# Unsplit query chunks and convolution products on VectorE in a hybrid decoder layer on eight cores

## The chip, the cores and the metric

One Trainium2 chip, all 8 cores. Each core runs the same program on its own rows; nothing is exchanged. The metric is the device time in microseconds (us) of the slowest core. The engines of a core are named as in the profile: PE (TensorE), ACT (ScalarE), DVE (VectorE), POOL (GpSimd), SP (SyncE, which here only issues transfers).

## The reference

One layer with two parallel branches, then a squared-ReLU MLP; 512 prompt positions and eight single decoding steps, model width 1024, everything in float32:

```python
xn = rmsnorm(x, norm1_g)
q, k, v, glu, gates = split(xn @ w_in)          # 3 x 1536, 2048, 2048 columns
q = rmsnorm(q, q_norm_g); k = rmsnorm(k, k_norm_g)      # per head of 64, 3 groups x 8 heads
u = glu_a * sigmoid(glu_b)
c = causal_dwconv(u, conv_w) + conv_b            # depthwise, 31 taps, per channel
c = silu(layernorm(c, conv_ln_g, conv_ln_b)) @ w_conv_out
a = combined(dilated window attention of 3 groups) @ w_attn_out
h = x + (sigmoid(g_a) * a + sigmoid(g_c) * c) @ w_o
y = h + square(relu(rmsnorm(h) @ w_ff1)) @ w_ff2
```

The updated key, value and convolution caches are outputs too; most of their rows are copies of the input caches.

## The kernel before, in words

A core owns 64 prompt rows of one parity and one decoding row (65 rows), and computes keys and values of 256 prompt positions for them. All weights stream once, in 76 chunks of 128 x 2048 floats (1.05 MB). The list `ORDER` fixes their order by hand, and index c of a chunk in it is the clock of the whole program:

- 0 to 20: 8 GLU chunks, 6 query chunks Q, KV 0 to 4 and the two halves of gate 0, interleaved (0 to 4 GLU, 5 GLU 5, 6 Q, 7 GLU 6, 8 Q, 9 GLU 7, 10 Q, 11 KV 0, 12 Q, 13 KV 1, 14 Q, 15 KV 2, 16 Q, 17 KV 3, 18 gate, 19 KV 4, 20 gate)
- 21 to 27: KV 5 to 11; 28 to 33: gates 1 to 3; 34, 35 ATTN; 36 to 39 CONV; 40 to 43 MERGE (`w_o`); 44 to 75 the MLP

**Weights.** SP loads chunk c into one of four raw buffers (a fifth joins at c = 21, a sixth at 31, `RAW_MORE`; the fifth lies where the convolution products were and waits for the eighth `conv_sum`). GLU chunks are multiplied from the raw buffer in plain fp32 (L524), and `chunk_done` frees the buffer. All others are split: ACT writes `w_high` (fp32r, L732), DVE `w_low` = raw - high (L936), and PE makes three fp32r products (L539/540/544 with 258 columns for KV, L571/572/576 with 512 columns for the row chunks); `low_done` frees the raw buffer. Behind the load of each of the chunks 4 to 32 SP issues one of 29 cache copies, 256 KB each in the main, from device memory to device memory (L479).

**Order on an engine.** PE runs chunk c, with the short jobs of `AMID[c]` in its middle and those of `BEHIND[c]` after it (transposes, means by a matmul with ones, attention scores). ACT and DVE loop over e: `jobs(e)` once chunk e is done, then the split of chunk e + 3 (ACT) or e + 2 (DVE), then `later(e)`. Short jobs share two auxiliary PSUM banks: the n-th waits until the result of the one two before it was read. After the last query chunk (e = `Q_NORM_AT`), `later` scales the queries, and the jobs `q_t` transpose them into `q_blk`, which DVE copies (L1004). `k_mean` j is the job in the middle of the chunk behind KV j.

**Convolution.** POOL multiplies per channel tile the 64 windows by the taps (L1192, two instructions, 1024 and 960 elements), alternating two buffers; DVE sums them (L1137) at the places of `CONV_SUM_AT`. The norm's mean and variance are matmuls with ones over eight tiles each (L623), behind KV 7 and KV 9.

```python
CONV_SUM_AT = [4, 5, 7, 8, 9, 11, 12, 13]
RAW_MORE = (21, 31)
...
                if COPY_AT <= c < COPY_AT + len(copies):
                    dst, src = copies[c - COPY_AT]
                    sp.dma_start(dst, src).then_inc(copied, 16)
```

## Time and profile before

| what | value |
|---|---|
| median of 3 runs | 347.28 us (346.16 to 359.97) |
| the profiled execution | 340.82 us |
| its span, slowest core (core 0) | 339.0 us |
| spans of the eight cores | 334.8 to 339.0 us |
| mean granted clock of TensorE | 0.980 to 0.995 of full |
| PE, DVE, ACT, POOL busy in the span | 91%, 73%, 60%, 21% |
| moved by transfers | 92.67 MB, 273 GB/s on average |

All rows come from the one profiled execution and its slowest core; they are about 2% below the median of the runs. A row of a group of instructions gives their number, the time that they cover together and the mean duration of one; matmuls overlap, so their spacing is read from the chain, not from the mean.

### The profile page before, as it was taken

How to read it: one execution, taken by the hardware profiler on the slowest of the kernel's cores; microseconds unless marked ns; L12 is line 12 of the kernel's file. 1: busy time of each engine (PE TensorE's matmuls, PEld its weight loads, DVE VectorE, ACT ScalarE, POOL GpSimd, SP SyncE). 2: the span in 40 equal slices, each digit the busy share in tenths (PEclk: the TensorE clock that was granted, in tenths of full speed). 3: DMA queues.
4: the chain of work that ended last, by engine and by line, in shares of the span. 5: the costliest groups of instructions: out<-in, count | busy, mean ns of one | idle time of the engine just before them, and what ended most of it. 6: DMA issues, size and time to landing. Idle time of an engine off the chain costs nothing.

```text
span 339.0 us, 4757 instructions; the slowest of 8 cores (334.8 to 339.0 us)
## 1 busy us (share of the span) xinstructions
PE 309.1 (91%) x1839; PEld 234.2 (69%) x1839; DVE 249.1 (73%) x217; ACT 202.4 (60%) x237; POOL 71.3 (21%) x49
## 2 busy tenths in 40 slices
PE   0897869987669999999999999999999999999996
PEld 0787757876658889999998767556556655555543
DVE  1575798897798966428157666999788898787775
ACT  3233433633666646645546767787679977776761
POOL 2003177999592500200220200000000000000000
PEclk9999997999799999999999999999999999999999
...
GB/s 128 321 331 311 300 262 300 222 268 271 291 271 234 264 235 287 275 197 329 144 258 262 147 221 276 259 300 328 354 323 329 339 338 360 337 342 347 342 198 33
DMA packets 16481, 92.67 MB, mean 273 GB/s; under 512 B 2278, under 2 KB 4647, under 8 KB 6474
## 3 DMA queue, kind: packets, MB, share of 16 engines
...
q10 hardware_dynamic: 1102, 1.76, 2.5%
q0 software_dynamic: 512, 1.13, 1.0%
...
## 4 chain that ended last, share of the span: by engine, by line
PE 60%; DMA 17%; DVE 12%; issue 4%; ACT 3%; SPq 3%; ACTq 1%; DVEq 0%
DMA w_raw<-weights 13%; PE ps L576 10%; PE ps L571 9%; PE ps L572 9%; DVE w_low L936 8%; PE ps L544 6%; PE ps L539 5%; PE ps L540 5%; PE ps L524 4%; DMA xn<-xt 4%; PE ps L631 2%; PE ps L693 2%; DVE xn L955 1%; PE ps L610 1%; ACT w_high L732 1%
## 5 line engine op out<-in xcount | busy, mean ns | idle before, releaser
L936 DVE TENSOR_TENSOR w_low<-w_raw,w_high 128x2048 fp32r<-128x2048 f32 x50 | 125.2, 2508 | 8.5 <-ACT w_high L732 5.8
L732 ACT ACTIVATE w_high<-w_raw 128x2048 fp32r<-128x2048 f32 x50 | 95.5, 1912 | 29.3 <-DMA w_raw<-weights 23.4
L1192 POOL TENSOR_TENSOR prod<-u,par 128x1024 f32<-128x1024 f32 (+1 forms) x16 | 47.7, 3016 | 39.9 <-DVE u L961 28.4
L539 PE MATMUL ps<-x_high,w_high 128*128 128x258 f32 x192 | 49.6, 294 | 2.9 <-ACT q_sq L754 2.9
L540 PE MATMUL ps<-x_low,w_high 128*128 128x258 f32 x192 | 48.3, 288 | 0.0
L539 PEld LDWEIGHTS ps<-x_high,w_high 128*128 128x128 f32 x192 | 37.0, 193 | 3.7 <-ACT q_sq L754 3.2
L540 PEld LDWEIGHTS ps<-x_low,w_high 128*128 128x128 f32 x192 | 37.2, 194 | 0.3
L524 PE MATMUL ps<-xn,w_raw 128*128 128x158 f32 x224 | 32.8, 304 | 2.3 <-ACT glu_sig L768 1.2
L524 PEld LDWEIGHTS ps<-xn,w_raw 128*128 128x128 f32 x224 | 31.1, 191 | 3.7 <-issue 3.0
L544 PE MATMUL ps<-x_high,w_low 128*128 128x258 f32 x192 | 27.6, 287 | 3.7 <-DVE w_low L936 3.7
L544 PEld LDWEIGHTS ps<-x_high,w_low 128*128 128x128 f32 x192 | 25.3, 193 | 4.1 <-DVE w_low L936 4.1
L571 PE MATMUL ps<-w_high,h_high 128*65 128x512 f32 x64 | 25.5, 398 | 0.5 <-DVE h_low L940 0.5
L571 PE MATMUL ps<-w_high,hid_high 128*65 128x512 f32 x64 | 25.2, 394 | 0.1
L572 PE MATMUL ps<-w_high,h_low 128*65 128x512 f32 x64 | 25.2, 393 | 0.0
L572 PE MATMUL ps<-w_high,hid_low 128*65 128x512 f32 x64 | 25.2, 393 | 0.0
L936 DVE TENSOR_TENSOR w_low<-w_raw_products,w_high 128x2048 fp32r<-128x2048 f32 x10 | 22.9, 2288 | 1.8 <-ACT w_high L732 1.4
L571 PE MATMUL ps<-w_high,x_high 128*65 128x512 f32 x56 | 22.9, 410 | 0.0
L572 PE MATMUL ps<-w_high,x_low 128*65 128x512 f32 x56 | 22.0, 394 | 0.0
L732 ACT ACTIVATE w_high<-w_raw_products 128x2048 fp32r<-128x2048 f32 x10 | 19.1, 1913 | 3.1 <-DMA w_raw_products<-weights 1.7
L790 ACT ACTIVATE sq<-ps 128x258 f32<-128x258 f32 x12 | 4.6, 385 | 25.9 <-PE ps L544 25.9
L936 DVE TENSOR_TENSOR w_low<-w_raw_x_low,w_high 128x2048 fp32r<-128x2048 f32 x8 | 18.3, 2282 | 2.0 <-PE ps L576 2.0
L736 ACT ACTIVATE rstd<-ps,stat 128x258 f32<-128x258 f32 x14 | 6.6, 474 | 20.0 <-PE ps L610 13.1
...
## 6 DMA issues: line engine op xcount, KB each, us to landing
w_raw<-weights SPq DMA_DIRECT2D x57, 1024.0 KB, 10.5
...
```

Source lines behind the costliest of these rows:

```text
L524: mm = pe.matmul(acc(GLU, n, tile)[:, 0:GLU_N], w[:, k, tile, :], x, start=k == 0, stop=k == KT - 1)
L539: pe.matmul(out, w_high[:, k, tile, :], x_high[:, x_set, k, :], start=k == 0, stop=False)
L540: pe.matmul(out, w_high[:, k, tile, :], x_low[:, x_set, k, :], start=False, stop=False)
L544: mm = pe.matmul(out, w_low[:, k, tile, :], x_high[:, x_set, k, :], start=False, stop=k == KT - 1)
L571: pe.matmul(out, rows_high[:, k0 + k, :], w_high[:, k, :], start=first and k == 0, stop=False)
L572: pe.matmul(out, rows_low[:, k0 + k, :], w_high[:, k, :], start=False, stop=False)
L576: mm = pe.matmul(out, rows_high[:, k0 + k, :], w_low[:, k, :], start=False, stop=last and k == 3)
L631: mm = pe.matmul(out[:, 0:P], v_tok[:, i % 2, n // 2, n % 2, :], probs_t[:, n * P:(n + 1) * P], start=n == 0, stop=n == 2 * G - 1)
L693: mm = pe.matmul(scores_ps[:, g * KEYS:(g + 1) * KEYS], q_blk[:, g, p, :], k_feat[:, p % 2, g, 0:KEYS], start=True, stop=True)
L732: act.activation(high[s % HIGH][:, :], raw[b][:, :], ACT.Copy).then_inc(high_done, 1)
L936: dve.tensor_tensor(low[s % LOW][:, :], raw[RAW_BUFFER[c][0]][:, :], high[s % HIGH][:, :].bitcast(F32), ALU.subtract).then_inc(low_done, 1)
L1192: pool.tensor_tensor(prods[n % 2][:, :, t0:t0 + taps], windows(u[:, n, u0:u0 + OWN], taps), by_tap, ALU.mult).then_inc(prod_done, 1)
```

## The change

- The six query chunks are no longer split: PE multiplies the 65 columns of `xn` with the raw weights in plain fp32 (`q_chunk`), and the chunk's end frees the raw buffer. Query chunks move one place forward: 5 Q, 6 Q, 7 GLU 5, 8 Q, 9 GLU 6, 10 Q, 11 GLU 7, 12 Q, 13 KV 0, 14 Q, 15 KV 1, 16 gate, 17 KV 2, 18 gate, 19 KV 3, 20 KV 4. From 21 to 33 the order is as before.
- The convolution products move from POOL to DVE, right ahead of their sum, with one product buffer. The eighth stands at e = 14. ACT no longer waits for `conv_sum` before `v_feat` of KV 2.
- DVE sums the eight tiles for mean and variance (`c_sum`), so that each is one matmul with ones.
- CONV chunks come before ATTN; gating and merging on DVE follow.
- No copy is issued behind chunks 4 to 7 and 15, one behind 8 to 14, two behind 16 to 26. The fifth raw buffer joins at chunk 19.

```diff
@@ -75,13 +75,11 @@
...
 ORDER = [(GLU, n, 0) for n in range(5)]
-_between = [(Q, 0, 0), (Q, 0, 1), (Q, 1, 0), (Q, 1, 1), (Q, 2, 0), (Q, 2, 1), (GATE, 0, 0), (GATE, 0, 1)]
-for _n in range(5, KT):
-    ORDER += [(GLU, _n, 0)] + _between[_n - 5:_n - 4]
-for _j in range(PAIRS * G):
-    ORDER += [(KV, _j, 0)] + _between[_j + 3:_j + 4]
+ORDER += [(Q, 0, 0), (Q, 0, 1), (GLU, 5, 0), (Q, 1, 0), (GLU, 6, 0), (Q, 1, 1), (GLU, 7, 0), (Q, 2, 0), (KV, 0, 0), (Q, 2, 1)]
+ORDER += [(KV, 1, 0), (GATE, 0, 0), (KV, 2, 0), (GATE, 0, 1)]
+ORDER += [(KV, _j, 0) for _j in range(3, PAIRS * G)]
 ORDER += [(GATE, n, half) for n in range(1, 4) for half in range(2)]
-ORDER += [(ATTN, 0, 0), (ATTN, 1, 0), (CONV, 0, 0), (CONV, 0, 1), (CONV, 1, 0), (CONV, 1, 1)]
@@ -92,7 +90,7 @@
...
-SPLIT_INDEX = [sum(kind != GLU for kind, _, _ in ORDER[:c]) for c in range(CHUNKS)]
+SPLIT_INDEX = [sum(kind not in (GLU, Q) for kind, _, _ in ORDER[:c]) for c in range(CHUNKS)]
@@ -123,7 +121,7 @@
...
-CONV_MEAN_AT, CONV_VAR_AT, CONV_ACT_AT = KV_AT[7], KV_AT[9], KV_END + 4
+CONV_MEAN_AT, CONV_VAR_AT, CONV_ACT_AT = KV_AT[7], KV_AT[9], KV_END + 3
@@ -137,7 +135,7 @@
...
-MERGED_T_AT = (AT[CONV, 1, 0], AT[MERGE, 0, 0])
+MERGED_T_AT = (AT[CONV, 1, 1], AT[MERGE, 0, 0])
@@ -157,15 +155,16 @@
...
-COPY_AT = 4
-CONV_SUM_AT = [4, 5, 7, 8, 9, 11, 12, 13]
+COPIES_BEHIND = {c: 1 for c in range(8, 15)}
+COPIES_BEHIND.update({c: 2 for c in range(16, 27)})
+CONV_SUM_AT = [4, 5, 6, 8, 9, 10, 12, 14]
...
-RAW_MORE = (21, 31)
+RAW_MORE = (19, 31)
@@ -186,7 +185,7 @@
...
 def is_split(c):
-    return ORDER[c][0] != GLU
+    return ORDER[c][0] not in (GLU, Q)
@@ -474,9 +471,11 @@
...
-                if COPY_AT <= c < COPY_AT + len(copies):
-                    dst, src = copies[c - COPY_AT]
+                for _ in range(COPIES_BEHIND.get(c, 0)):
+                    dst, src = copies[sent]
                     sp.dma_start(dst, src).then_inc(copied, 16)
+                    sent += 1
+            assert sent == len(copies)
@@ -547,8 +546,24 @@
...
             x_own_high, x_own_low = (x[:, 1, :, OWN_AT:OWN_AT + ROWS] for x in (x_high, x_low))
-            operands = {Q: (x_own_high, x_own_low), CONV: (c_high, c_low), GATE: (x_own_high, x_own_low),
+            operands = {CONV: (c_high, c_low), GATE: (x_own_high, x_own_low),
                         ATTN: (attn_high, attn_low), MERGE: (m_high, m_low), FF1: (h_high, h_low), FF2: (hid_high, hid_low)}
+
+            def q_chunk(c, n, half):
+
+                b, fill, _ = RAW_BUFFER[c]
+                w = by_row(raw[b])
+                out, k0 = acc(Q, n)[0:ROWS, :], 4 * half
+                if half == 0:
+                    open_acc(Q, n)
+                pe.wait_ge(x_norm, 2 * KT)
+                pe.wait_ge(raw_full[b], 16 * fill)
+                for k in range(4):
+                    mm = pe.matmul(out, xn[:, 1, k0 + k, OWN_AT:OWN_AT + ROWS], w[:, k, :], start=half == 0 and k == 0,
+                                   stop=half == 1 and k == 3)
+                    if k == 1:
+                        amid(c)
+                mm.then_inc(chunk_done, 1)
             def row_chunk(c, kind, n, half):
@@ -617,11 +632,8 @@
...
-                    src, ready = (c_all, c_bias) if kind == "c_mean" else (c_sq, c_sq_done)
-                    pe.wait_ge(ready, 1)
-                    for k in range(KT):
-                        mm = pe.matmul(out[:, 0:LN_N], ones, src[:, k * ROWS:k * ROWS + LN_N], start=k == 0, stop=k == KT - 1)
-                    close_aux(job, mm)
+                    pe.wait_ge(c_sum_done, 1 if kind == "c_mean" else 2)
@@ -792,9 +806,6 @@
...
-                    if j == 2:
-
-                        act.wait_ge(conv_sum, KT)
                     act.activation(v_feat[:, p % 2, g, :], acc(KV, j, 1)[:, 0:XC], ACT.Copy).then_inc(v_done, 1)
@@ -1024,13 +1035,16 @@
...
+                if kind == CONV and half == 1:
+                    gate_conv(n)
                 if kind == ATTN:
                     dve.wait_ge(*gate_ready(0, n))
                     cols = slice(n * HALF, (n + 1) * HALF)
                     dve.tensor_tensor(a_tok[:, cols], acc(ATTN, n)[0:ROWS, :], gates[n][:, 0, :], ALU.mult).then_inc(a_gated, 1)
-                if kind == CONV and half == 1:
-                    gate_conv(n)
-                    merge(n)
+                    if n == 0:
+                        merge(0)
+                if e == AT[ATTN, 1, 0]:
@@ -1133,14 +1147,28 @@
...
                     t = CONV_SUM_AT.index(e)
+                    if t == 0:
+                        dve.wait_ge(par_in, 16)
+                    dve.wait_ge(u_done, t + 1)
+                    if t:
+                        dve.wait_ge(conv_sum, t)
+                    for t0, taps, u0 in ((0, EVEN_TAPS, ODD_N), (EVEN_TAPS, ODD_TAPS, 0)):
+                        by_tap = chan[:, t, t0:t0 + taps].unsqueeze(1).broadcast_to([P, OWN, taps])
+                        dve.tensor_tensor(prod[:, :, t0:t0 + taps], windows(u[:, t, u0:u0 + OWN], taps), by_tap,
+                                          ALU.mult).then_inc(prod_done, 1)
                     dve.wait_ge(prod_done, 2 * (t + 1))
-                    dve.tensor_reduce(c_tiles[:, t, 0:OWN], prods[t % 2][:, :, :], AX.X, ALU.add).then_inc(conv_sum, 1)
+                    dve.tensor_reduce(c_tiles[:, t, 0:OWN], prod[:, :, :], AX.X, ALU.add).then_inc(conv_sum, 1)
                 if e == S_CONV_AT:
                     dve.wait_ge(s_prod_done, 1)
                     dve.tensor_reduce(c_tiles[:, :, OWN:ROWS], s_prod[:, :, :], AX.X, ALU.add).then_inc(conv_sum, 1)
                     dve.wait_ge(conv_sum, KT + 1)
-                    dve.wait_ge(zero_done, 3)
+                    dve.wait_ge(zero_done, 2)
                     dve.tensor_tensor(c_tiles, c_tiles, over_rows(chan[:, :, C_BIAS], KT), ALU.add).then_inc(c_bias, 1)
+                    dve.wait_ge(c_bias, 1)
+                    dve.tensor_reduce(c_sum[:, 0, :], c_tiles.rearrange("p k c -> p c k"), AX.X, ALU.add).then_inc(c_sum_done, 1)
+                if e == CONV_MEAN_AT + 1:
+                    dve.wait_ge(c_sq_done, 1)
+                    dve.tensor_reduce(c_sum[:, 1, :], c_sq_tiles.rearrange("p k c -> p c k"), AX.X, ALU.add).then_inc(c_sum_done, 1)
@@ -1165,7 +1193,6 @@
@@ -1174,23 +1201,9 @@
...
             pool.wait_ge(par_in, 16)
-            for n in range(KT):
-
-                pool.wait_ge(u_done, n + 1)
-                if n == 1:
-
-                    pool.wait_ge(x_low_done, 1)
-                if n >= 2:
-                    pool.wait_ge(conv_sum, n - 1)
-                if n == KT - 1:
-
-                    pool.wait_ge(gain_in, 16)
-                    pool.tensor_scalar(gain_q[:, :], gain_q[:, :], -1.0 / E ** 0.5, None, ALU.mult).then_inc(gain_done, 1)
-                    query_gain(0)
-                for t0, taps, u0 in ((0, EVEN_TAPS, ODD_N), (EVEN_TAPS, ODD_TAPS, 0)):
-                    by_tap = chan[:, n, t0:t0 + taps].unsqueeze(1).broadcast_to([P, OWN, taps])
-                    pool.tensor_tensor(prods[n % 2][:, :, t0:t0 + taps], windows(u[:, n, u0:u0 + OWN], taps), by_tap,
-                                       ALU.mult).then_inc(prod_done, 1)
+            pool.wait_ge(gain_in, 16)
+            pool.tensor_scalar(gain_q[:, :], gain_q[:, :], -1.0 / E ** 0.5, None, ALU.mult).then_inc(gain_done, 1)
+            query_gain(0)
```

## Rows read from the trace of the kernel before

**Rows 1.** the page: its head, busy time by engine, PE's share in 40 slices

```profile
span 339.0 us, 4757 instructions; the slowest of 8 cores (334.8 to 339.0 us)
...
PE 309.1 (91%) x1839; PEld 234.2 (69%) x1839; DVE 249.1 (73%) x217; ACT 202.4 (60%) x237; POOL 71.3 (21%) x49
...
PE   0897869987669999999999999999999999999996
```

**Rows 2.** windows of the slowest core: us, busy us by engine, granted clock, DMA share, GB/s

```profile
35.00:134.60 99.60, 86.73 (x564) 73.76 (x563) 83.63 (x69) 51.44 (x64) 57.33 (x25) 0.97 0.93 266
67.00:93.00 26.00, 20.15 (x126) 17.14 (x125) 21.75 (x13) 12.24 (x15) 21.85 (x8) 0.93 0.99 275
129.00:184.00 55.00, 55.00 (x443) 53.79 (x443) 27.39 (x37) 29.91 (x51) 5.57 (x10) 1.00 0.89 253
242.00:318.00 76.00, 75.31 (x351) 44.67 (x352) 63.61 (x39) 60.70 (x56) 0.00 (x0) 1.00 1.00 340
```

**Rows 3.** waits of the core: engine, line, what it waited for, total, times, longest

```profile
ACT w_high L732 <- DMA w_raw<-weights: 23.4, 15, 4.8
...
PE ps L544 <- DVE w_low L936: 3.7, 2, 2.6
...
PE ps L539 <- ACT q_sq L754: 2.9, 1, 2.9
```

**Rows 4.** timeline of VectorE, 29 to 101 us: start, duration, instruction

```profile
30.69 7.15 DVE L955 SCALAR_TENSOR_TENSOR xn<-xn,gain,rstd 128x258 f32<-128x258 f32 x8
37.76 0.31 DVE L961 TENSOR_TENSOR u<-ps,glu_sig 128x158 f32<-128x158 f32 x1
...
86.85 0.48 DVE L1097 SCALAR_TENSOR_TENSOR k_feat<-ps,par,rstd 128x258 f32<-128x258 f32 x1 [3.35 <-ACT rstd L738]
...
94.30 6.39 DVE L936 TENSOR_TENSOR w_low<-w_raw,w_high 128x2048 fp32r<-128x2048 f32 x1
```

**Rows 5.** groups by line and shape, VectorE, 35 to 108 us: busy, mean ns

```profile
L936 DVE TENSOR_TENSOR w_low<-w_raw,w_high 128x2048 fp32r<-128x2048 f32 x10 | 33.7, 3382 | 0.9 <-ACT w_high L732 0.9
L1137 DVE TENSOR_REDUCE c_all<-prod 128x64 f32<-128x1984 f32 x8 | 17.7, 2207 | 0.4 <-POOL prod L1192 0.4
```

**Rows 6.** groups by line and shape, whole span

```profile
L1192 POOL TENSOR_TENSOR prod<-u,par 128x1024 f32<-128x1024 f32 x8 | 24.5, 3064 | 39.9 <-DVE u L961 28.4 <-DVE x_low L940 7.1 <-DVE c_all L1137 4.4
...
L948 DVE TENSOR_REDUCE sq<-x_sq 128x258 f32<-128x1032 f32 x4 | 7.6, 1926 | 2.4 <-ACT x_sq L747 2.4
...
L1143 DVE TENSOR_TENSOR c_all<-c_all,par 128x520 f32<-128x520 f32 x1 | 0.7, 699 | 0.0
```

**Rows 7.** groups by line, 242 to 318 us

```profile
L936 DVE TENSOR_TENSOR w_low<-w_raw,w_high 128x2048 fp32r<-128x2048 f32 x18 | 41.0, 2287 | 5.1 <-ACT w_high L732 4.9 <-PE ps L576 0.3
```

**Rows 8.** the chain that ended last, in order of time: start us, us, what

```profile
41.03 4.55 PE ps L524 x32
...
102.10 0.12 PE ps L540
...
105.09 0.23 PE ps L572
...
149.51 1.76 PE ps L623 x16
151.26 1.32 PE ps L693 x6
...
212.17 0.43 ACT attn_high L863
```

**Rows 9.** timeline of ScalarE, 133 to 136 us: the square behind chunk 21

```profile
134.68 0.39 ACT L790 ACTIVATE sq<-ps 128x258 f32<-128x258 f32 x1 [2.51 <-PE ps L544]
```

**Rows 10.** timeline of SyncE's queue, 67 to 107 us: issues of copies and of load 21

```profile
67.31 0.62 SPq L479 DMA_DIRECT2D v_copy<-cache_v  x1
...
92.64 0.62 SPq L479 DMA_DIRECT2D k_copy<-cache_k  x1
...
106.37 1.32 SPq L450 DMA_DIRECT2D w_raw_products<-weights  x1
```

More of the change, by code:

```diff
@@ L77 @@
 ORDER = [(GLU, n, 0) for n in range(5)]
-_between = [(Q, 0, 0), (Q, 0, 1), (Q, 1, 0), (Q, 1, 1), (Q, 2, 0), (Q, 2, 1), (GATE, 0, 0), (GATE, 0, 1)]
-for _n in range(5, KT):
-    ORDER += [(GLU, _n, 0)] + _between[_n - 5:_n - 4]
-for _j in range(PAIRS * G):
-    ORDER += [(KV, _j, 0)] + _between[_j + 3:_j + 4]
+ORDER += [(Q, 0, 0), (Q, 0, 1), (GLU, 5, 0), (Q, 1, 0), (GLU, 6, 0), (Q, 1, 1), (GLU, 7, 0), (Q, 2, 0), (KV, 0, 0), (Q, 2, 1)]
+ORDER += [(KV, 1, 0), (GATE, 0, 0), (KV, 2, 0), (GATE, 0, 1)]
+ORDER += [(KV, _j, 0) for _j in range(3, PAIRS * G)]
 ORDER += [(GATE, n, half) for n in range(1, 4) for half in range(2)]
-ORDER += [(ATTN, 0, 0), (ATTN, 1, 0), (CONV, 0, 0), (CONV, 0, 1), (CONV, 1, 0), (CONV, 1, 1)]
+ORDER += [(CONV, 0, 0), (CONV, 0, 1), (CONV, 1, 0), (ATTN, 0, 0), (CONV, 1, 1), (ATTN, 1, 0)]
 ORDER += [(MERGE, 0, 0), (MERGE, 1, 0), (MERGE, 0, 1), (MERGE, 1, 1)]
@@ L271, in build_step @@
         PROD0 = at
-        prod_0, at = place("prod_0", [P, OWN, CW], F32, at)
+        prod, at = place("prod", [P, OWN, CW], F32, at)
         at = PROD0 + 2 * 4 * D
         s_prod, at = place("s_prod", [P, KT, CW], F32, at)
-        LN_N = 96
-        c_all, at = place("c_all", [P, KT * ROWS + LN_N - ROWS], F32, at)
+        c_all, at = place("c_all", [P, KT * ROWS], F32, at)
         glu_sig, at = place("glu_sig", [P, 2, GLU_N], F32, at)
@@ L281, in build_step @@
         ln_rstd, at = place("ln_rstd", [P, ROWS], F32, at)
-        c_sq, at2 = place("c_sq", [P, KT * ROWS + LN_N - ROWS], F32, U0)
+        c_sum, at = place("c_sum", [P, 2, ROWS], F32, at)
+        c_sq, at2 = place("c_sq", [P, KT * ROWS], F32, U0)
         c_act, at2 = place("c_act", [P, KT, ROWS], F32, at2)
         assert at2 <= PROD0
-        prod_1, at2 = place("prod_1", [P, OWN, CW], F32, XN_END - 4 * OWN * CW)
-        prods = (prod_0, prod_1)
-        assert at2 <= XN_END
         k_feat, at2 = place("k_feat", [P, 2, G, XC], F32, XN0)
@@ L355, in head_columns @@
             return bass.AP(a.tensor, a.offset, [a.ap[0], [step, PAIRS]])
-        c_tiles = c_all[:, 0:KT * ROWS].rearrange("p (k c) -> p k c", k=KT)
-        c_sq_tiles = c_sq[:, 0:KT * ROWS].rearrange("p (k c) -> p k c", k=KT)
+        c_tiles = c_all[:, :].rearrange("p (k c) -> p k c", k=KT)
+        c_sq_tiles = c_sq[:, :].rearrange("p (k c) -> p k c", k=KT)
         raw_full = [sem(f"raw_full{i}") for i in range(len(raw))]
@@ L374, in build_step @@
         prod_done, s_prod_done, conv_sum = sem("prod_done"), sem("s_prod_done"), sem("conv_sum")
-        c_bias, c_centred, c_sq_done = sem("c_bias"), sem("c_centred"), sem("c_sq_done")
+        c_bias, c_centred, c_sq_done, c_sum_done = sem("c_bias"), sem("c_centred"), sem("c_sq_done"), sem("c_sum_done")
         c_ln, c_rstd, c_scaled = sem("c_ln"), sem("c_rstd"), sem("c_scaled")
@@ L468, in _ @@
             sp.dma_start(by_tile(raw[0])[:, :, 1, :], first[:, :, 1, :]).then_inc(raw_full[0], 16)
+            sent = 0
             for c in range(1, CHUNKS):
@@ L557, in row_chunk @@
                 rows_high, rows_low = operands[kind]
-                ready, value = {Q: (x_low_done, 2), CONV: (c_low_done, 1), GATE: (x_low_done, 2), ATTN: (attn_low_done, 1),
+                ready, value = {CONV: (c_low_done, 1), GATE: (x_low_done, 2), ATTN: (attn_low_done, 1),
                                 MERGE: (m_low_done, half + 1), FF1: (h_low_done, half + 1), FF2: (hid_low_done, n + 1)}[kind]
@@ L619, in short @@
                     out = open_aux(job)
-                    src, ready = (c_all, c_bias) if kind == "c_mean" else (c_sq, c_sq_done)
-                    pe.wait_ge(ready, 1)
-                    for k in range(KT):
-                        mm = pe.matmul(out[:, 0:LN_N], ones, src[:, k * ROWS:k * ROWS + LN_N], start=k == 0, stop=k == KT - 1)
-                    close_aux(job, mm)
+                    pe.wait_ge(c_sum_done, 1 if kind == "c_mean" else 2)
+                    close_aux(job, pe.matmul(out[:, 0:ROWS], ones, c_sum[:, 0 if kind == "c_mean" else 1, :], start=True, stop=True))
                 elif kind == "pv":
@@ L707, in _ @@
                     kv_chunk(c, n)
+                elif kind == Q:
+                    q_chunk(c, n, half)
                 else:
```

4 lines of the change are left out of this document (2 added, 2 removed).

## The prediction

> **What bounds the kernel now.** I read the page first: TensorE (PE) is busy 91% of a 339.0 us span, and its digits fall below 9 almost only in the first third [rows 1]. Then the stages. From 129 to 184 us PE is busy for all 55.0 us, from 242 to 318 for 75.3 of 76; from 35.0 to 134.6 it is busy 86.7 of 99.6 us, and there alone the granted clock is below full (0.97) [rows 2]. So the change has to earn its time in two places: idle PE before 134.6 us, and PE work taken away after it. The last stage, where the transfers run at a share of 1.00 and 340 GB/s [rows 2], begins as early as PE gets there, since each weight load is released by `low_done` of an earlier chunk: time saved ahead of it is kept.
>
> Which waits end last in the first third? PE waited for `w_low` at L544 and for ScalarE at L539; ScalarE waited 23.4 us for weights before `w_high` [rows 3]. The splits of chunk 6 on thus sit on the path: weight, `w_high`, `w_low`, matmul. VectorE is late for a second reason. Its `w_low` takes 3382 ns from 35 to 108 us, where GpSimd multiplies, and 2287 ns from 242 to 318 us, where it does nothing [rows 5, 7]. The longest one took 6.39 us (94.3), and the scaling of `xn` 7.15 us [rows 4]: eight instructions of 0.4 us each would be 3.3. It held up `u` until 37.76 [rows 4].
>
> **The change, part by part. Its sum is made against the profiled run's 340.8 us; the median shown is 347.3, 6.5 above it, and I carry the difference in us over unchanged.**
>
> 1. *Query chunks in plain fp32.* PE: such a chunk is now twelve matmuls of 0.23 us, 2.8 us [rows 8]. No plain fp32 matmul of 512 columns is in the trace. One of 256 shows as two records, six records in 1.32 us, 0.22 each [rows 8]; at 512 columns a record is 0.43, a chunk of eight 3.45 us. The other bound is the 158-column form, 32 records in 4.55 us, or 0.142 [rows 8]: by columns that is 0.46, 3.7 us a chunk. I take 3.45, since 256 is the nearer shape: +0.65 each, +3.9 us on PE. Removed are six `w_high` on ScalarE and six `w_low` on VectorE, 2.3 us each uncontended and 3.4 as they stand. The raw buffer is now released by the end of the matmuls and no longer by `w_low`.
>  The rule that speaks against this step is from the Trainium skill, FP8 and Floating Point Precision, TensorE Precision Notes: true fp32 takes four passes through the array. At one pass for each 0.23 us record, four passes are 0.93 us a matmul and 3.7 us a chunk, so the sum by the page would be 1.7 us worse than by the 256-column row; the direction agrees with that row.
>
> 2. *Products to VectorE.* Removed: 16 GpSimd instructions of about 3.0 us [rows 6], and with them the slow-down. Added: a product of 1024 and one of 960 elements. VectorE does 520 elements with a broadcast operand in 0.70 and 2048 in 2.29 us [rows 6, 7], so 0.15 + 1.04 per thousand: 1.2 + 1.15 = 2.4 us per tile. With the sum that follows (2.2 us [rows 5]) one of the eight steps is 4.6 us. The other bound is the strided sum of L948, 1.87 ns per element [rows 6]: 3.7 us for the pair. The products run over 16 and 15 consecutive floats, which is nearer to the plain form, so 2.4.
>
> 3. *Where the PE idle time goes.* Without any stall, PE would need for chunks 4 to 21 what it was busy (86.7), plus 3.9 for the queries, less the 3% lost at half clock (3.0): 87.6 us. The most that can be gained by chunk 21, which ends at 134.6 [rows 9] and is KV 5 in both orders, is 99.6 - 87.6 = 12.0 us.
>  What is late next is VectorE. The eighth product and sum stand in `later(14)`, behind the three query scalings and ahead of the `q_blk` copies of `jobs(15)`. The copies free the auxiliary bank for which `k_mean` 1 in chunk 16 waits; queued behind it on PE are its low part, KV 2, and everything after. PE unhindered reaches that point at 35.0 + four GLU chunks at 4.55 (18.2) + six queries (20.7) + two KV chunks of 48 matmuls at 0.12 (11.6) + some 3 for transposes and short jobs + 1.9 for eight matmuls = 90.4 us. VectorE begins `x_low` near 35.9 (scaling shortened to 3.3 us, then `x_high` 1.9) and has before it: two `x_low` 4.6, five `u` 1.6, eight steps 36.6, three query sums 2.0, three `w_low` 6.9, small copies, `k_feat` 0.9, query scalings 2.2, copies 1.2: 56 us, so 91.9 if it never waits. It will wait: 3.35 us for `rstd` ahead of the first `k_feat` now [rows 4], and for ScalarE's `w_high` and `q_sq`, some 1 to 2 more; I take 5 and get 97. The stall is 6.6 us (from 1.5 to 9), and what is left of the 12.0 is 5.4.
>
> 4. *The norm's sums.* c_mean and c_var are now 16 matmul records each, 1.76 us [rows 8], in the stretch where PE has no idle time. One ones-matmul of two records of 65 columns is about 0.2: -3.1 us on PE. VectorE gets two reductions of 520 elements, each between 0.6 us by the L1137 price and 1.0 by that of L948; it is busy 27.4 of 55 us there [rows 2], and both are done two chunks ahead. Free; without that cover they would cost 2 us.
>
> 5. *CONV before ATTN.* Chunk 34 now waits for the split of `attn` (0.43 us on ScalarE [rows 8] and as much on VectorE, 0.4 of PE idle); convolution chunks have been ready for longer: -0.6. The merges keep their distance of one chunk.
>
> 6. *Copies.* None behind chunks 4 to 7, two behind 16 to 26. From 67 to 93 us the transfers ran at share 0.99 with 275 GB/s, against 340 without copies [rows 2]. The 7.15 MB of that stretch would take 21.0 us at 340; the six copies issued from 67.31 to 92.64 us [rows 10] cost the other 5 us, so one copy costs some 0.9 + 0.8 for its own 256 KB, 1.7 us; a weight chunk of 1.05 MB costs 3.1 at 340 GB/s. Four copies fewer early are worth 7 us of transfer time, and this is what lets weights arrive for PE's faster pace through chunks 8 to 13 (a load with its copy is 4.8 us, two of them 9.6, against 8.0 of PE for a query and a GLU chunk: the transfers fall behind by 0.8 a chunk, 5 us in six chunks, and the head start of 7 covers it; without it PE would stand those 5 us). Later the load of chunk 19 waits in SP's queue for the eighth sum (`conv_sum`, at 97 us, where now the load of chunk 21 goes out at 106.37 [rows 10]), with the loads of 20 to 22 and eight copies queued behind it. They need 4 x 3.1 + 8 x 1.7 = 26 us, so chunk 22 lands near 123; PE wants it near 129. Hidden, by 6 us.
>
> Sum: 5.4 + 3.1 + 0.6 = 9.1 us. 340.8 - 9 = 331.8, and on the scale of the median **338**.
>
> **Rivals.**
> - *VectorE later still* (0.24): products at 3.7 instead of 2.4 us move the eighth step by 8 x 1.3 = 10.6 us; the stall is 17, the loss at chunk 21 is 5, and 3.7 is saved after it: about 349. A third of that excess (3.5) gives 342. For it: VectorE is the engine with most work there already; against: it loses all contention. The Trainium skill (GPSIMD Engine Reference, Key points) says that VectorE is about 2x faster at elementwise work; half of GpSimd's 3.0 is 1.5 us per product, which would give 5 us more on VectorE and some 343.
> - *VectorE on time* (0.20): the stall falls to 1.5 and PE runs through: gain 10.5 + 3.7 = 14.2, 333. For it: PE's other reasons to be late are gone, and the bound without waits is only 1.5 late. Against: the `rstd` wait does not go away.
> - *Transfers too late, slower than before* (0.08): the bunched loads with two copies each. From 97 us on, nine loads (19 to 27) and 16 copies have to land by about 170 us: 9 x 3.1 + 16c. That holds up to c = 2.8 us a copy; at c = 4, 92 us are needed and chunk 27 is 19 us late, giving 338 + 19 = 357. For it: copies in pairs; against: c is 1.7 in the stretch with the densest copies.
> - *My sum* (0.48): gains from 7 to 12 us, 335 to 341 with the waits on VectorE between 3 and 8 us. Its own range.
>
> **How the numbers follow.** 2% is 7 us, about what a measurement of this kernel can tell from no change, so the limits are 340.3 and 354. My case lies mostly below 340.3 (0.42 of 0.48), the second rival wholly (0.20), and the first with 0.03: faster 0.65. Same: 0.06 + 0.21 = 0.27. Slower 0.08. The range is 329 to 346: a stall of nothing (12.0 + 3.7 saved) gives 331.6, and 2.6 more are left for busy time that only overlaps; above, it takes in rival one to the middle of its excess and leaves out the rest of it and the third, about 0.18.
>
> **What will show it.** A query chunk of eight records of 0.43 us; `w_low` at 2.3 us everywhere; `xn` scaling near 3.3 us; products at 1.2 and 1.15 us on VectorE; ScalarE's `sq` of chunk 21 near 129 instead of 134.68; PE idle before L610 in chunk 16 for 5 to 8 us, ended by the `q_blk` copies; full PE from there to the end of the attention stage, shorter by 3 us; the last stage unchanged. I am wrong if PE waits for weights between chunks 8 and 13, if the wait in chunk 16 is absent or above 10 us, or if `w_high` waits for transfers from chunk 19 to 27.

## The result and the profile after

The changed kernel takes 350.74 us (median of four, 347.75 to 353.96); the kernel before, run beside it, 346.72. In some executions the cores of one die show a lower granted clock and take longer; the ratios leave these out. The ratio is 1.0155, with a 95% interval of 1.0106 to 1.0204: slower, and clear of no change; whether by less or more than 2% the interval leaves open. I had forecast 338 us and a range of 329 to 346; it is 1.5% slower than before and not 2.7% faster.

The page of the kernel after, its slowest core (7): head, busy time, slices and three groups.

```profile
span 352.2 us, 4633 instructions; the slowest of 8 cores (332.5 to 352.2 us)
...
PE 316.3 (90%) x1787; PEld 232.6 (66%) x1787; DVE 240.7 (68%) x229; ACT 191.3 (54%) x231; POOL 22.3 (6%) x32
...
PE   0896959995695979889999999999999999999996
...
L947 DVE TENSOR_TENSOR w_low<-w_raw,w_high 128x2048 fp32r<-128x2048 f32 x44 | 100.6, 2289 | 11.7 <-ACT w_high L746 6.9
...
L562 PE MATMUL ps<-w_raw,xn 128*65 128x512 f32 x48 | 25.8, 684 | 0.0
...
L1157 DVE TENSOR_TENSOR prod<-u,par 128x1024 f32<-128x1024 f32 (+1 forms) x16 | 19.1, 1232 | 2.4 <-PE ps L562 2.3
```

Against [rows 1] GpSimd's time has fallen from 71.3 to 22.3 us and VectorE's from 249.1 to 240.7, as meant. But PE's digits below 9 now reach to slice 18 (of 8.8 us each), some 158 us; before they ended after slice 12, at 102. The head says more: the cores, 334.8 to 339.0 us before, now lie 20 us apart.

Span and mean granted clock of each core after:

```profile
core 0: 348.4 us, clock 0.966
core 1: 335.1 us, clock 0.992
core 2: 332.8 us, clock 0.990
core 3: 346.0 us, clock 0.980
core 4: 350.0 us, clock 0.975
core 5: 338.4 us, clock 0.990
core 6: 332.5 us, clock 0.990
core 7: 352.2 us, clock 0.971
```

Read them by pairs, 0 with 1, 2 with 3 and so on. In each pair one core is at 332 to 338 us and the other at 346 to 352. This profiled execution is the longest of the four and not in the ratio, but the one of 350.69 us shows the same split (348.9 with 333.9, 347.4 with 331.4, 344.6 with 332.9, 346.5 with 333.4); the one of 347.75, the fastest, shows less of it (1.5 to 7.5 us). Over the three that are in the ratio the mean of the pairs' faster cores is 335.7 and of their slower ones 346.3, a difference of 10.6; before it was 337.7 and 340.8 over 18 executions, a difference of 3.1. So the change made half of the cores 2 us faster and the other half 5.5 slower, and the time is that of the slowest.

The windows of core 0 (slow) after:

```profile
core 0: us, PE busy (x) PEld busy (x) DVE busy (x) ACT busy (x) POOL busy (x), PEclk, DMA share, GB/s
35.00:73.00 38.00, 38.00 (x194) 25.67 (x192) 34.02 (x28) 8.73 (x14) 3.06 (x2) 1.00 0.99 277
73.00:105.00 32.00, 23.25 (x126) 17.86 (x124) 18.94 (x17) 14.57 (x18) 5.95 (x4) 0.84 0.87 235
105.00:150.00 45.00, 36.64 (x243) 33.23 (x244) 22.13 (x30) 18.05 (x29) 3.85 (x4) 0.89 0.93 221
```

And two of core 1 (fast), the same columns:

```profile
73.00:105.00 32.00, 22.83 (x137) 17.04 (x137) 24.00 (x27) 15.74 (x21) 5.97 (x4) 0.95 0.85 247
105.00:150.00 45.00, 44.69 (x351) 42.76 (x350) 24.67 (x30) 24.46 (x37) 5.56 (x8) 1.00 0.99 256
```

From 35 to 73 us PE is now full on core 0 (32.5 us of 38 before), and busy for 33.3 to 37.8 on the others. From 73 to 105 it is idle for 9 us on both; the slow core also has the lower granted clock there (0.84), behind one long wait (ScalarE waited 10.1 us for the weights of chunk 13). From 105 to 150 the fast core has almost no idle time (0.3 us), and the slow one 8.4 us, at 221 GB/s against 256.

The same in ends of chunks, us from the start, from the timelines: core 0 before reached the end of chunk 12 at 82, of 21 at 134.6, of 27 at 183.6, of 43 at 241.7. After, core 2: 72, 132.6, 178.8, 236.3. Core 0: 73.5, 149.0, 195.2, 252.8. A lead of 10 us at chunk 12 (some 2 of it because a KV chunk has moved from there to behind it) is down to 2 on the fast core by chunk 21, and on the slow core it is a delay of 14. Not every core had that lead: over the eight cores chunk 12 ends at 72.2 to 81.7 us, and the slowest, core 7, was there at 81.7, against 82.6 before.

**Ahead of chunk 16: waits that come and go with the core.** Two lines of PE after, of core 4 and of core 0:

```profile
48.30 0.95 PE L617 MATMUL ps<-cst,cache_rows 128*128 128x128 f32 x3 [4.74 <-DMA cache_rows<-cache_k]
```

```profile
78.91 0.58 PE L538 MATMUL ps<-x_high,w_high 128*128 128x258 f32 x1 [5.41 <-ACT w_high L746]
```

The first is the transposes of cached keys behind chunk 5, which PE now reaches before the rows have landed: a wait of 0 to 4.7 us after, of 0 to 2.2 before. The second is chunk 13, late by its weights: PE waits 0 to 5.4 us for `w_high` there. No run was made on either.

**First loss: VectorE in chunk 16, on every core.** Timeline of PE, then of VectorE, then VectorE's waits from 73 to 103 us, core 2 after:

```profile
92.70 0.43 PE L600 MATMUL ps<-cst,q_tok 65*128 65x65 f32 x4 [2.16 <-DVE q_tok L1105]
...
99.21 0.70 PE L625 MATMUL ps<-sq,cst 128*128 128x258 f32 x2 [2.19 <-DVE s_q L1016]
```

```profile
93.68 2.28 DVE L1157 TENSOR_TENSOR prod<-u,par 128x1024 f32<-128x1024 f32 x2
...
96.00 2.22 DVE L1160 TENSOR_REDUCE c_all<-prod 128x64 f32<-128x1984 f32 x1
...
98.13 0.41 DVE L1015 COPY q_blk<-ps 64x256 f32<-64x256 f32 x1
```

```profile
DVE k_feat L1111 <- ACT rstd L752: 2.0, 1, 2.0
DVE w_low L947 <- ACT w_high L746: 1.8, 1, 1.8
DVE q_tok L1105 <- ACT stat L752: 1.4, 1, 1.4
DVE stat L1005 <- ACT q_sq L768: 0.8, 1, 0.8
```

The eighth product and its sum run from 93.68 to 98.2 us, right ahead of the `q_blk` copies. Chunk 16, some 4 us of work, lasts from 90.5 to 102.4 here and 8.5 to 12.2 us on the eight cores. PE is idle for only 4.9 of the 8 us that core 2 loses. The other 3 go with the clock: behind the first wait the granted clock is 0.68 (92 to 97 us) and 0.78 (97 to 103), and the matmuls L586 and L587 start 0.43 us apart, where they start 0.23 apart in the fastest version below, whose clock there is 1.00.

**Second loss: the weights, on one core of each pair.** Timeline of ScalarE, core 0 (slow) after, and its SyncE queue:

```profile
113.80 1.92 ACT L746 ACTIVATE w_high<-w_raw_products 128x2048 fp32r<-128x2048 f32 x1 [4.83 <-DMA w_raw_products<-weights]
...
120.12 1.92 ACT L746 ACTIVATE w_high<-w_raw 128x2048 fp32r<-128x2048 f32 x1 [2.67 <-DMA w_raw<-weights]
126.81 1.91 ACT L746 ACTIVATE w_high<-w_raw 128x2048 fp32r<-128x2048 f32 x1 [3.21 <-DMA w_raw<-weights]
...
136.73 1.91 ACT L746 ACTIVATE w_high<-w_raw 128x2048 fp32r<-128x2048 f32 x1 [7.46 <-DMA w_raw<-weights]
```

```profile
93.16 0.59 SPq L476 DMA_DIRECT2D k_copy<-cache_k  x1
105.84 0.33 SPq L446 DMA_DIRECT2D w_raw_products<-weights  x1
106.21 1.90 SPq L476 DMA_DIRECT2D k_copy<-cache_k  x2
108.16 0.73 SPq L446 DMA_DIRECT2D w_raw<-weights  x1
...
114.98 0.63 SPq L446 DMA_DIRECT2D w_raw<-weights  x1
```

The load of chunk 19 waits for the eighth sum, so SyncE issues nothing from 93.8 to 105.84 us; then five loads and eight copies go out within 10 us. Meanwhile the transfers themselves run dry. The window 102.6 to 108 us of core 0, whose share is 0.01 at 3 GB/s:

```profile
102.60:108.00 5.40, 2.94 (x9) 1.34 (x8) 5.24 (x11) 2.37 (x2) 0.00 (x0) 0.82 0.01 3
```

The four `w_high` above are those of chunks 19 to 22, and ScalarE waits 18.2 us for them. On core 2 the load of 19 goes out at 98.24 and that of chunk 22 lands at 119, 21 us later; on core 0 it lands at 136.7, 31 us after 105.84. PE itself does not wait for chunk 22 there. ScalarE does, and on ScalarE the norm of the keys of an earlier chunk (`rstd`) stands behind that split. Core 0, VectorE and PE:

```profile
139.49 0.48 DVE L1111 SCALAR_TENSOR_TENSOR k_feat<-ps,par,rstd 128x258 f32<-128x258 f32 x1 [8.38 <-ACT rstd L752]
```

```profile
140.12 0.55 PE L538 MATMUL ps<-x_high,w_high 128*128 128x258 f32 x1 [5.59 <-DVE k_feat L1111]
```

### The profile page after: what moved, and what is told of

It is laid out like the page before. It is cut to its first block, busy times and chain, and to the rows that moved or that the text cites. A ratio compares the mean times of both kernels' runs of the same rounds, so it can differ in the third digit from the quotient of the medians.

```text
span 352.2 us, 4633 instructions; the slowest of 8 cores (332.5 to 352.2 us)
## 1 busy us (share of the span) xinstructions
PE 316.3 (90%) x1787; PEld 232.6 (66%) x1787; DVE 240.7 (68%) x229; ACT 191.3 (54%) x231; POOL 22.3 (6%) x32
## 4 chain that ended last, share of the span: by engine, by line
PE 63%; DMA 20%; DVE 8%; issue 3%; SPq 3%; ACT 3%; ACTq 0%; DVEq 0%
DMA w_raw<-weights 12%; PE ps L591 12%; PE ps L586 12%; PE ps L587 12%; PE ps L562 5%; DMA xn<-xt 4%; PE ps L523 4%; PE ps L538 3%; PE ps L539 3%; DVE w_low L947 3%; PE ps L543 3%; DMA cache_rows<-cache_k 3%; PE ps L643 2%; PE ps L705 1%; PE ps L712 1%
## 5 line engine op out<-in xcount | busy, mean ns | idle before, releaser
L947 DVE TENSOR_TENSOR w_low<-w_raw,w_high 128x2048 fp32r<-128x2048 f32 x44 | 100.6, 2289 | 11.7 <-ACT w_high L746 6.9
L746 ACT ACTIVATE w_high<-w_raw 128x2048 fp32r<-128x2048 f32 x44 | 84.1, 1911 | 39.1 <-DMA w_raw<-weights 33.3
L538 PE MATMUL ps<-x_high,w_high 128*128 128x258 f32 x192 | 52.4, 307 | 4.7 <-ACT w_high L746 2.9
L539 PE MATMUL ps<-x_low,w_high 128*128 128x258 f32 x192 | 49.8, 294 | 0.0
L538 PEld LDWEIGHTS ps<-x_high,w_high 128*128 128x128 f32 x192 | 38.7, 202 | 6.7 <-ACT w_high L746 4.4
L586 PE MATMUL ps<-w_high,h_high 128*65 128x512 f32 x64 | 25.4, 397 | 0.5 <-DVE h_low L951 0.5
L562 PE MATMUL ps<-w_raw,xn 128*65 128x512 f32 x48 | 25.8, 684 | 0.0
L586 PE MATMUL ps<-w_high,hid_high 128*65 128x512 f32 x64 | 25.2, 393 | 0.0
L587 PE MATMUL ps<-w_high,hid_low 128*65 128x512 f32 x64 | 25.2, 393 | 0.0
L587 PE MATMUL ps<-w_high,h_low 128*65 128x512 f32 x64 | 25.1, 392 | 0.0
L1111 DVE SCALAR_TENSOR_TENSOR k_feat<-ps,par,rstd 128x258 f32<-128x258 f32 x12 | 5.8, 486 | 28.1 <-ACT rstd L752 28.1
L1157 DVE TENSOR_TENSOR prod<-u,par 128x1024 f32<-128x1024 f32 (+1 forms) x16 | 19.1, 1232 | 2.4 <-PE ps L562 2.3
L1160 DVE TENSOR_REDUCE c_all<-prod 128x64 f32<-128x1984 f32 x8 | 17.8, 2220 | 0.3
L591 PE MATMUL ps<-w_low,h_high 128*65 128x512 f32 x64 | 17.4, 394 | 0.5 <-DVE w_low L947 0.3
## 6 DMA issues: line engine op xcount, KB each, us to landing
w_raw<-weights SPq DMA_DIRECT2D x57, 1024.0 KB, 10.6
```

Of the source, the lines that this page charges most:

```text
L538: pe.matmul(out, w_high[:, k, tile, :], x_high[:, x_set, k, :], start=k == 0, stop=False)
L539: pe.matmul(out, w_high[:, k, tile, :], x_low[:, x_set, k, :], start=False, stop=False)
L562: mm = pe.matmul(out, xn[:, 1, k0 + k, OWN_AT:OWN_AT + ROWS], w[:, k, :], start=half == 0 and k == 0, stop=half == 1 and k == 3)
L586: pe.matmul(out, rows_high[:, k0 + k, :], w_high[:, k, :], start=first and k == 0, stop=False)
L587: pe.matmul(out, rows_low[:, k0 + k, :], w_high[:, k, :], start=False, stop=False)
L591: mm = pe.matmul(out, rows_high[:, k0 + k, :], w_low[:, k, :], start=False, stop=last and k == 3)
```

## The experiments

Diffs are against the changed kernel, except for those named "before", which are against the kernel before. Ratios are to the kernel before on the same chip. The first six are about the two losses.

**The old copies under the new kernel.**

```diff
-COPIES_BEHIND = {c: 1 for c in range(8, 15)}
-COPIES_BEHIND.update({c: 2 for c in range(16, 27)})
+COPIES_BEHIND = {c: 1 for c in range(4, 33)}
```

> The changed kernel with the old places of the cache copies: one behind each of the chunks 4 to 32. Theory A (transfers): in the changed kernel the doubled copies behind chunks 16 to 26 slow the weights, and the cores that get less of the memory pay for it (in the profile of the changed kernel core 0 waits 8 us for chunk 21, which landed at 127 us, and the spans run from 332 to 352). Then this run's slowest core comes down by 6 to 12 us, to 337 to 345, and the spans draw together. Theory B (the VectorE wait in chunk 16 alone cancels the gain, and the copies are without effect): 345 to 351, spans still apart. Theory C (faster use of the weights in the front makes one core of a pair of cores run ahead and starve the other, whatever the copies do): 345 to 351, and in each pair (0,1), (2,3), (4,5), (6,7) one core at 332 and one at 345 or more.

1.0077 (1.0033 to 1.0122), cores 338 to 343. Half of the loss goes, though the interval still meets that of the change (from 1.0106), and half of the split (faster and slower core of a pair 338.1 and 343.4 in the mean). It is still not faster than before: chunk 16 takes 10 to 11 us, and chunk 21 ends at 137 to 143.

**The new copies under the kernel before.**

```diff
-COPY_AT = 4
+COPIES_BEHIND = {c: 1 for c in range(8, 15)}
+COPIES_BEHIND.update({c: 2 for c in range(16, 27)})
```

> The kernel before with the new places of the copies alone (one behind chunks 8 to 14, two behind 16 to 26). Theory A: the doubled copies do harm by themselves: 2 to 8 us slower than before, and chunks 20 to 27 land later than before (chunk 27 at 152 us there). Theory C: no difference beyond 2 us, spans within 5 us of each other, since PE is not faster. If copies early are what is dear, it is 2 to 5 us faster.

1.0125 (1.0076 to 1.0174). Chunk 27 lands at 163 to 168 us instead of 142 to 152, and chunk 21 ends at 137 to 145 instead of 132 to 136. The new places of the copies cost this kernel nearly as much, without any of the other edits: this is the clearest of the runs. It does not tell the pairs from the other places.

**The eighth product and sum behind the `q_blk` copies**, the raw buffer it uses given back two chunks later:

```diff
-CONV_SUM_AT = [4, 5, 6, 8, 9, 10, 12, 14]
+CONV_SUM_AT = [4, 5, 6, 8, 9, 10, 12, 15]
-RAW_MORE = (19, 31)
+RAW_MORE = (21, 31)
```

> The changed kernel with the eighth product and sum behind chunk 15 (after the q_blk copies) and the fifth raw buffer joining at chunk 21, so that neither the q_blk copies nor the load of chunk 19 waits for that sum. In the changed kernel chunk 16 takes 11.9 us on PE on an undisturbed core, of which some 8 are the wait. Theory of the VectorE wait: chunk 16 falls to 5 to 7 us on every core, and the undisturbed cores end 4 to 6 us earlier (near 327). Theory A adds: loads of chunks 19 to 22 are no longer bunched (they go out within 7 us at 98 to 105 now), so the slow cores gain as much or more: 340 to 344 for the slowest. If the wait only moves to another place, chunk 17 or 18 grows by as much, and the time stays at 347 to 351.

1.0074 (1.0035 to 1.0114). On core 0 chunk 16 takes 5.4 us (92.4 to 97.9), since the `q_blk` copies come first; over the cores it is 4 to 10 us, not the 5 to 7 on every core that I expected. SyncE issues load 19 at 87 to 94 us, and the transfers no longer run dry. But what was won in chunk 16 is in part waited away behind it; ScalarE of this kernel, core 0, at the weights of chunk 23:

```profile
130.23 1.91 ACT L746 ACTIVATE w_high<-w_raw 128x2048 fp32r<-128x2048 f32 x1 [4.06 <-DMA w_raw<-weights]
```

**Both undone.**

```diff
+COPIES_BEHIND = {c: 1 for c in range(4, 33)}
+CONV_SUM_AT = [4, 5, 6, 8, 9, 10, 12, 15]
+RAW_MORE = (21, 31)
```

> The changed kernel with both repairs: the copies one behind each of the chunks 4 to 32, and the eighth product behind chunk 15 with the fifth raw buffer at 21. Alone they gave ratios of 1.0077 and 1.0074 against the kernel before, where the changed kernel has 1.0155. If the two losses are separate, this gives about 1.000 (344 us beside 344). If the loads are the limit of the front in any case (chunk 20 lands at 112 to 121 us with old copies, in the kernel before at 112), the repair of chunk 16 is worth less here and 1.004 comes out. If they cost the same time twice, it is 0.99.

One execution of four counts, 344.83 us, against a median of 345.62 before: no interval, and so only a hint that both repairs together bring the kernel back to where before is, and no further.

**No copies at all, after and before.** Both leave the 28 copies of the caches out, so those outputs are not written.

```diff
+COPIES_BEHIND = {8: 1}
-            copies.append((state_copy, state[D:(CW - 1) * D]))
+            copies = [(state_copy, state[D:(CW - 1) * D])]
```

> The changed kernel without the 28 copies of the key and value caches (only the small copy of the convolution state is left); those outputs are not written. Theory A: all cores end near each other at 325 to 333, chunk 21 lands before 112 us everywhere. Theory C: the spans stay apart by 10 us or more in each pair of cores though 7 MB less are moved. Theory B: 340 or more, since only the wait in chunk 16 matters.

0.9752 (0.9645 to 0.9859) from two executions; the cores with a granted clock of 0.98 or more take 328 to 334 us, and chunk 20 ends at 120 to 126. Chunk 16 still takes 9 us on these cores, 3.4 to 3.7 of them idle. So some 5 us of that loss are VectorE's and not the transfers'.

> The kernel before without the 28 copies of the key and value caches; those outputs are not written. The changed kernel without them had 0.975 of the kernel before. Theory F (the front is bound by transfers, so a faster PE and VectorE gain nothing while the copies are there): this kernel gains clearly less from losing the copies than the changed one does, 0.985 to 1.0, since its PE is held up by the splits and the slowed VectorE. If it too gives 0.97 to 0.98, the unsplit queries and the moved products gain nothing even with transfers out of the way, and PE or VectorE is what they fill up again.

No execution of this one gives a ratio, but its cores with a clock of 0.98 or more take 336 to 342 us, the same as with the copies. Windows 35 to 105 us of core 4, of this kernel and then of the kernel before:

```profile
35.00:105.00 70.00, 58.99 (x363) 49.64 (x362) 63.13 (x38) 34.72 (x40) 51.66 (x18) 0.95 0.74 234
```

```profile
35.00:105.00 70.00, 56.36 (x359) 47.67 (x358) 61.84 (x38) 32.46 (x38) 52.23 (x19) 0.98 0.93 270
```

The transfers' share falls from 0.93 to 0.74 and PE gains little (2.6 us busy, at a lower clock). The front of the kernel before is held by the engines, that of the kernel after by the transfers too: with one copy behind each chunk, leaving the copies out changes nothing that can be seen in the kernel before and takes the changed one from 1.0077 to 0.9752. Other places of the copies do cost the kernel before something (1.0125 above, 1.0086 below).

**Query chunks split as before**, everything else as after:

```diff
-    return ORDER[c][0] not in (GLU, Q)
+    return ORDER[c][0] != GLU
-                elif kind == Q:
-                    q_chunk(c, n, half)
```

> The changed kernel with the query chunks split into high and low again, all else kept (order, products on VectorE, copies). PE gets back 0.6 us per chunk (now 3.43 against 2.8) but each needs 1.9 us of ScalarE and 2.3 of VectorE, where VectorE is already the late one in front of chunk 16. If the unsplit chunk is worth its price: 3 to 8 us slower than the changed kernel (1.02 to 1.04 of before). If the front is bound by transfers: the same 1.015.

1.0258 (1.0204 to 1.0312) from two executions, 1% more than with them unsplit (the two intervals touch). From 35 to 110 us on core 0 PE waits for `w_low` again (lines and their idle time):

```profile
L591 PE MATMUL ps<-w_low,x_high 128*65 128x512 f32 x24 | 6.7, 402 | 5.5 <-DVE w_low L945 5.5
L543 PE MATMUL ps<-x_high,w_low 128*128 128x258 f32 x32 | 5.5, 323 | 3.8 <-DVE w_low L945 3.8
```

So step 1 seems to be worth about 3.6 us, though PE works some 4 us more by it.

**Where can the copies go?** With the eighth sum behind the `q_blk` copies, the copies were moved three ways.

```diff
+COPIES_BEHIND = {c: 1 for c in range(17, 46)}
```

> The changed kernel with the repair of chunk 16 and with all copies late, one behind each of the chunks 17 to 45, so that none runs beside the first 17 loads and most fall into 120 to 240 us, where the transfers have idle time (share 0.57 to 0.9). If the copies in the front are the limit: chunk 16 lands at 80 us as without copies (85 to 91 now), chunk 20 ends near 118, and the whole is at 0.985 to 0.995 of before. If copies cost the same wherever they are, because the whole kernel is near its transfer bound: 1.00 to 1.01, with the loss in chunks 40 to 60.

1.0009 (0.9973 to 1.0044), where I expected 0.985 to 0.995 or 1.00 to 1.01. Chunk 20 ends at 116 to 124 (before 126 to 130), and chunk 33 is up to 11 us ahead of before; then chunks 44 to 59 take 53 to 56 us instead of 47.4. Window 215 to 235 us of core 0 shows what became of it, with PE busy 17.21 of 20 us, and 277 GB/s where the copies and the last stage's loads share the queues:

```profile
215.00:235.00 20.00, 17.21 (x75) 9.92 (x74) 14.62 (x13) 8.54 (x7) 0.00 (x0) 0.91 1.00 277
```

```diff
+COPIES_BEHIND = {c: 1 for c in range(18, 25)}
+COPIES_BEHIND.update({c: 2 for c in range(25, 36)})
```

> The changed kernel with the eighth product behind chunk 15, the fifth raw buffer at 21, and the copies where the loads have the most slack: one behind each of the chunks 18 to 24, two behind 25 to 35. With all of them behind 17 to 45 the front gained 6 to 9 us (chunk 20 ended at 116 to 124 us, before at 127 to 130), and the last copies gave it back between chunks 33 and 59 (54 us from 43 to 59 in place of 47.5). If copies are what took the gain, at whichever place loads have no slack: the lead of 6 to 9 us is kept, spans 328 to 338, ratio 0.975 to 0.985. If copies cost the same everywhere: 1.000 again, with chunks 25 to 33 late. Loads 25 to 37 (13 x 3.1 us) and 22 copies (1.7 us each) need 77 us of some 85 there.

`copies_mid`: 0.9958 (0.9918 to 0.9997), a smaller gain than the expected one: chunks 34 to 43 take 31 to 35 us and 44 to 59 49 to 51, where with the change's copies they take 28.4 and 47.4. The kernel before with those same copies:

> The kernel before with the same places of the copies (one behind 18 to 24, two behind 25 to 35) and nothing else changed. If its front is held by the splits and by the slowed VectorE and not by transfers (without any copies its undisturbed cores ended at 336 to 342, as with them), it gains at most 1% (0.99 to 1.00). If transfers hold it as much as the changed kernel: 0.975 to 0.985, and the change itself is worth nothing.

1.0086 (1.0056 to 1.0116): it has no lead that such copies could use, and pays for them. By the two ratios the rest of the change, with its eighth sum moved, is worth 1.3% where both have these copies.

```diff
+COPIES_BEHIND = {18: 1}
+COPIES_BEHIND.update({c: 2 for c in range(19, 33)})
```

> As copies_mid, but the copies end earlier: one behind chunk 18, two behind 19 to 32. In copies_mid the lead of 8 to 13 us at chunk 33 (198 to 204 us, before 211 to 214) shrank by 4 to 5 us up to chunk 43, where chunk 33 had landed only at 191 us on the slower core of a pair, while chunks 23 and 27 had landed 12 to 20 us before their use. If that is the copies again, chunk 33 lands at 176 to 184 us, chunks 33 to 43 take 29 to 31 us, and the ratio is 0.98 to 0.99. If instead chunks 20 to 27 now have to wait for their weights on the slower cores, as in the changed kernel, it is 1.00 or more.

0.9897 (0.981 to 0.9985), from three executions: of all versions with the whole output the lowest ratio, though its interval overlaps that of `copies_mid` and comes close to 1. Windows and a PE timeline of core 0, the fast core of its pair (332.4 us):

```profile
35.00:105.00 70.00, 67.94 (x396) 50.29 (x395) 63.21 (x60) 30.48 (x43) 8.34 (x6) 1.00 0.84 269
105.00:150.00 45.00, 45.00 (x359) 43.89 (x358) 26.26 (x32) 26.20 (x41) 5.56 (x8) 1.00 0.98 252
...
215.00:330.00 115.00, 108.74 (x488) 60.57 (x486) 91.70 (x59) 81.99 (x70) 0.00 (x0) 1.00 0.93 312
```

```profile
92.10 0.59 PE L625 MATMUL ps<-sq,cst 128*128 128x258 f32 x2
```

PE is idle for 2.1 us from 35 to 105, where core 0 after is for 8.8 (38.00 and 23.25 busy of 70) and the fast core 1 for 10.8. L625 has no wait left, chunk 16 takes 4 us (90 to 94; 3.9 to 4.3 on all cores), and chunk 21 ends at 124. Core 1, with 343.2 us the one that sets this execution's time, is not cured; it still has 4.5 us of idle PE here, and chunk 21 ends at 131.7:

```profile
105.00:150.00 45.00, 40.49 (x311) 38.01 (x310) 25.21 (x30) 22.48 (x36) 5.56 (x8) 1.00 0.94 211
```

Chunk 33 landed at 187 to 200 us, not at the 176 to 184 expected. Some of the lead is given back at the end: PE of core 0 is busy 108.7 of 115 us, where before it was 113.3. The waits of ScalarE from 215 to 330 us, core 0, here and then before:

```profile
ACT w_high L746 <- DMA w_raw<-weights: 16.3, 14, 1.9
```

```profile
ACT w_high L732 <- DMA w_raw<-weights: 5.4, 7, 1.1
```

**The same copies with the eighth sum where the change has it** (only the two copy lines of that diff).

> The changed kernel with the copies of copies_kv and nothing else: the eighth product stays at 14, the fifth raw buffer at 19. It gives the price of the wait in chunk 16 when loads are not in the way: chunk 16 takes 9 to 12 us instead of 4 to 6, and the loads of 19 to 22 go out together. Theory of two separate losses: 2 to 5 us slower than copies_kv (0.7 to 1.5%). If loads hide that wait, the two are equal within 0.3%.

1.0053 (1.0003 to 1.0103). Chunk 16 takes 9 us again; PE of core 0:

```profile
101.05 1.08 PE L625 MATMUL ps<-sq,cst 128*128 128x258 f32 x2 [3.47 <-DVE s_q L1016]
```

The place of that one sum, with that of the fifth raw buffer, is worth 1.6%, some 5 us, about what chunk 16 is longer; with the change's own copies, moving both gained 0.8%. With the sum here the transfers run dry again, for 6 to 8 us between 88 and 104. No run moved the sum and left the buffer, or the other way round, so PE's wait and the late loads are not told apart by it.

## Why the prediction was wrong, step by step

**What held.** *Step 1*: the eight records of a query chunk take 3.58 us (my 3.45, and 3.7 by the other bound). The four passes of the Trainium skill (FP8 and Floating Point Precision, TensorE Precision Notes) had made it 3.7 by my estimate; the measured chunk lies between. *Step 2*: products at 1.23 us, 2.28 for the pair (my 2.4), a step of 4.5 (my 4.6); against GpSimd's 3.06 us [rows 6] that is 2.5 times as fast, where the Trainium skill (GPSIMD Engine Reference, Key points) has about 2; `w_low` at 2.29 us throughout; the `xn` scaling 3.26 (my 3.3) where it was 7.15. *Step 4*: from chunk 21 to 27 core 2 takes 46.2 us for 49.0 before, -2.8 (my -3.1); the reductions are 1.10 us each, a little above my upper bound of 1.0, and nothing waits for them. The chain that ended last, on core 2, has a query chunk and the first ones-matmul (my price 0.2; the second is 0.40):

```profile
43.65 3.58 PE ps L562 x8
...
147.59 0.17 PE ps L636 x2
```

*Step 5*: chunks 34 to 43 take 28.4 us for 29.0, the -0.6 predicted (the order there is three CONV chunks, ATTN, CONV, ATTN).

**Step 3, the VectorE wait: right mechanism, too small a loss.** I had the eighth product done at 97 and PE there at 90.4 us. Core 2 had 98.2 and 90.5; VectorE's waits in that stretch were 6.0 us, for my 5, and slower cores reach both later. PE then loses not 6.6 but about 8 us in chunk 16 (11.9 for a chunk that takes 4 in the repaired kernel). Its idle time is less than mine, 4.9 us, in two waits, at L600 for `q_tok` and at L625 for `s_q`; the other 3 us come with the lower clock behind them (0.68 and 0.78), for which my sum had nothing. Without the transfers' part the loss is 5 us (chunk 16 takes 9 without copies). On the fast cores little was left at chunk 21: its square, [rows 9] before and predicted near 129, in core 2's timeline of ScalarE:

```profile
132.62 0.39 ACT L804 ACTIVATE sq<-ps 128x258 f32<-128x258 f32 x1 [1.02 <-PE ps L543]
```

"PE unhindered", too, held only for the fast cores: core 0 has done chunk 15 at 98.7, having waited 5.4 us in chunk 13, and core 4 had waited 4.7 for cached rows. A wait for weights between chunks 8 and 13 was one of my signs of being wrong, and on five of the eight cores PE lost from 0.8 to 5.4 us to it: the head start of step 6 did not cover them.

**Step 6, the copies: the step that failed.** It said "Hidden, by 6 us". What the runs showed in its place: on core 0 chunk 22 landed at 136.7, 7.5 us after ScalarE stood ready to split it, and PE was idle for 5.6 us by it. I took 1.7 us a copy and 26 us from the issue of load 19 to the landing of load 22. The mean was near: 21 us on core 2, 31 on core 0. Less 4 x 3.1 that is 1.1 and 2.3 us for each of the eight copies that I counted; counted over the six that go out ahead of load 22, it is 1.45 and 3.1. Four things went wrong with it. I read the one core of before, and took its transfer rate for everyone's. I started the sum at 97 us, where the slow core issues load 19 at 105.84, because its VectorE, whose sum the load waits for, was itself behind: the losses of steps 3 and 6 feed one another. While SyncE waits, the transfers have nothing to do, for 1 to 5 us over the eight cores (102.6 to 108 on core 0); I had queued the loads but not seen that gap. And the slack of 6 us was counted against PE at 129, where ScalarE wants the chunk first and holds the norm of an earlier one behind it.

So the rival "Transfers too late" had the mechanism, in another place: I had asked for 2.8 us a copy on chunk 27 before it decides, but it decides on chunks 19 to 22, at 2.3 or 3.1 by either count. Its test was in my text: `w_high` waits for transfers from chunk 19 on. That the copies' new places are a cause is shown by putting them into the kernel before (1.0125), and taking them out of the new one agrees (1.0077). The gap in the transfers is a second cause by the traces; it goes together with the eighth sum's place, and no run has it alone.

**Why the slower core.** The split goes by pairs. The Trainium skill (HBM Reference, Specifications) says that the two cores of a domain share its bandwidth. The trace agrees so far as core 0 had 221 GB/s and core 1 256 in the stretch from 105 to 150 us, 245 and 273 before; some of core 0's deficit is the gap, which lasts until 108. Why a small lead of one core grows is not shown: no run moved one core alone.

**A premise that was too simple.** I wrote that time saved ahead of the last stage is kept. Of the 10.5 us lead that the fastest version has at chunk 43 on core 0 (231.2 for 241.7), 6.6 arrive at the end (332.4 for 339.0), as ScalarE waits 16.3 us there for weights. Its core 1 is at chunk 43 at 241.0, with no lead to speak of, and ends at 343.2.

**Adding up.** The forecast gain was 9.1 us and the outcome a loss of about 5. Steps 3 and 6, repaired, give 1.0155 - 0.9897 = 2.6%, some 9 us (two ratios taken at different times, each to the kernel before), and what is left of the forecast gain is 3.6 us. Open is the exact share of each of the losses: the version with both undone has one execution, the gap in the transfers and PE's wait were moved together, and the waits ahead of chunk 16 were not tried.
